# The attention's output projection gathered behind the eight SSD groups, with its gates kept in the product's buffer

### What does this kernel compute?

```python
proj = x @ lp['w_in']                     # gates | z | xBC | dt | q_a | kv_a
g_ssm, g_mla = jnp.split(jax.nn.sigmoid(gate_pre + lp['b_gate']), 2, axis=-1)
...
yh, s_fin = _ssd(xh, dt, a, bm, cm, s0, chunk)       # 8 groups of 4 heads
yh = yh + xh * lp['d_skip'].reshape(SSM_GROUPS, HEADS_PER_GROUP, 1)
yg = (yh.reshape(bsz, L, D_INNER) * jax.nn.silu(z)).reshape(bsz, L, SSM_GROUPS, D_INNER // SSM_GROUPS)
yg = _rmsnorm(yg).reshape(bsz, L, D_INNER) * lp['ssm_norm_g']
y_ssm = yg @ lp['w_ssm_proj']
...
o = _mla_attend(q_nope, q_pe, ckv_all, kpe_all, lp['w_uk'], lp['w_uv'], pos, k_pos)
y_mla = o @ lp['w_mla_proj']              # 2048 -> 1024: the sixteen chunks "m"
mix = (g_ssm * y_ssm + g_mla * y_mla) @ lp['w_out']
```

### Which lines change?

The sixteen chunks of the attention's projection leave the groups: all stand behind group 7, in one row. In the groups, the chunk of the next group's z takes the place that it had in groups 0 and 1. The four passes of o_low, of which groups 1 and 2 did two each, become one in each of the groups 3 to 6. The gate of the projection is no longer written to a ring of three tiles (tm) but to the buffer mixm, where the gated product later overwrites it.

```diff
@@ -101,9 +101,7 @@
         names += [("v", i, 0), ("v", i, 1), *x[5:7]]
     for g in range(GROUPS):
         names += [("z", 2 * g), ("z", 2 * g + 1), ("gs", g), ("gm", g)]
-        if g >= 2:
-            names += [("m", g - 2, 0), ("m", g - 2, 1)]
-    names += [("m", g, k) for g in range(GROUPS - 2, GROUPS) for k in range(2)]
+    names += [("m", g, k) for g in range(GROUPS) for k in range(2)]
     names += [("s", b, k) for k in range(2) for b in range(4)]
     names += [("s", b, k) for b in range(4, KB) for k in range(2)]
     names += [("o", b) for b in range(KB)] + [("u", b) for b in range(FB)]
@@ -271,7 +269,6 @@
         sqs = after("sqs", [P, 2, T])
         yt = after("yt", [P, 2, T])
         rstd = after("rstd", [P, 2, T])
-        tm = after("tm", [P, 3, T])
         mixt = after("mixt", [P, 2, T])
 
 
@@ -767,8 +764,8 @@
             pe.wait_ge(acum_split, 2)
             decay_rows(0)
             for g in range(GROUPS):
-                if g not in (1, 2):
-                    dense(("z", 2 * g), open_turn(("z", 2 * g)))
+                if g == 0:
+                    dense(("z", 0), open_turn(("z", 0)))
                 pe.wait_ge(silu_done, XB + GROUPS + g + 1)
                 tokens(g, 0)
                 cb_products(g)
@@ -779,21 +776,13 @@
                 dense(("gm", g), open_turn(("gm", g)))
                 outputs(g)
                 states(g)
-                if g >= 2:
-                    if g == 2:
-                        pe.wait_ge(o_lo, ROUNDS // 2)
-                    out = open_turn(("m", g - 2, 0))
-                    dense(("m", g - 2, 0), out, o_rows, 0, True, False)
                 if g + 1 < GROUPS:
                     decay_rows(g + 1)
-                if g >= 2:
-                    if g == 2:
-                        pe.wait_ge(o_lo, ROUNDS)
-                    dense(("m", g - 2, 1), out, o_rows, 8, False, True)
-                else:
+                if g + 1 < GROUPS:
                     dense(("z", 2 * g + 2), open_turn(("z", 2 * g + 2)))
                 square_sums(g)
-            for g in range(GROUPS - 2, GROUPS):
+            pe.wait_ge(o_lo, ROUNDS)
+            for g in range(GROUPS):
                 out = open_turn(("m", g, 0))
                 dense(("m", g, 0), out, o_rows, 0, True, False)
                 dense(("m", g, 1), out, o_rows, 8, False, True)
@@ -1161,16 +1150,12 @@
                 if g < 2:
                     o_high(3 * g)
                 ahead(("gm", g))
-                gate(("gm", g), tm[:, g % 3, :], KB + g)
+                gate(("gm", g), mixm[:, g, :], KB + g)
                 if g == 0:
                     o_high(1)
-                if g >= 2:
-                    ahead(("m", g - 2, 0))
                 squares(g)
                 if g:
                     norm_high(g - 1)
-                if g >= 2:
-                    ahead(("m", g - 2, 1))
                 if g + 1 < GROUPS:
                     sample_decays(g + 1)
 
@@ -1179,12 +1164,13 @@
                 act.wait_ge(mix_t, b + 1)
                 act.activation(mix_h[:, b, :], mixt[:, b % 2, :], ACT.Identity, scale=0.5).then_inc(mix_hi, 1)
 
-            ahead(("m", GROUPS - 2, 0))
-            root(GROUPS - 1)
-            ahead(("m", GROUPS - 2, 1))
-            ahead(("m", GROUPS - 1, 0))
-            norm_high(GROUPS - 1)
-            ahead(("m", GROUPS - 1, 1))
+            for g in range(GROUPS):
+                ahead(("m", g, 0))
+                if g == 0:
+                    root(GROUPS - 1)
+                ahead(("m", g, 1))
+                if g == 0:
+                    norm_high(GROUPS - 1)
             ahead(("s", 0, 0))
             ahead(("s", 1, 0))
             ahead(("s", 2, 0))
@@ -1620,7 +1606,7 @@
             def mla_gated(g):
                 wait_used(dve, ("m", g, 1))
                 wait_evac(dve, ("gm", g))
-                stt(mixm[:, g, :], tm[:, g % 3, :], 1.0, acc_of(("m", g, 0))[:, 0:T], ALU.add, ALU.mult
+                stt(mixm[:, g, :], mixm[:, g, :], 1.0, acc_of(("m", g, 0))[:, 0:T], ALU.add, ALU.mult
                     ).then_inc(acc_sem(("m", g, 0)), 1)
 
             wait_used(dve, att_last)
@@ -1628,18 +1614,14 @@
             conv(CB - 1)
             for g in range(GROUPS):
                 ahead(("z", 2 * g))
-                if g >= 3:
-                    mla_gated(g - 3)
                 tokens(g, 0)
                 ending(g, 0)
-                if g == 1:
-                    o_low(0)
                 ahead(("z", 2 * g + 1))
                 products(g)
                 tokens(g, 1)
                 ending(g, 1)
-                if 1 <= g <= 2:
-                    o_low(g)
+                if 3 <= g < 3 + ROUNDS:
+                    o_low(g - 3)
                 ahead(("gs", g))
                 tokens(g, 2)
                 ending(g, 2)
@@ -1649,30 +1631,25 @@
                 ahead(("gm", g))
                 gated(g)
                 end_state(g)
-                if g == 2:
-                    o_low(3)
                 square_add(g)
-                if g >= 2:
-                    ahead(("m", g - 2, 0))
                 if g:
                     normed(g - 1)
                 if g + 1 < GROUPS:
                     decay_log(g + 1)
-                if g >= 2:
-                    ahead(("m", g - 2, 1))
                 if g:
                     norm_low(g - 1)
 
 
-            ahead(("m", GROUPS - 2, 0))
-            mla_gated(GROUPS - 3)
-            inverse_root(GROUPS - 1)
-            ahead(("m", GROUPS - 2, 1))
-            normed(GROUPS - 1)
-            ahead(("m", GROUPS - 1, 0))
-            mla_gated(GROUPS - 2)
-            norm_low(GROUPS - 1)
-            ahead(("m", GROUPS - 1, 1))
+            for g in range(GROUPS):
+                ahead(("m", g, 0))
+                if g == 0:
+                    inverse_root(GROUPS - 1)
+                else:
+                    mla_gated(g - 1)
+                ahead(("m", g, 1))
+                if g == 0:
+                    normed(GROUPS - 1)
+                    norm_low(GROUPS - 1)
             ahead(("s", 0, 0))
             mla_gated(GROUPS - 1)
             ahead(("s", 1, 0))
```

### Where does the old version spend its time?

How to read it: one execution, slowest core, us unless ns; L and a number is a source line. 1 busy time by engine, 2 the same in 40 slices (tenths; PEclk the granted TensorE clock), 3 DMA queues, 4 the chain that set the end, 5 groups by cost and what they waited for, 6 DMA issues and landing times.

```text
span 833.8 us, 15669 instructions
## 1 busy us (share of the span) xinstructions
PE 804.9 (97%) x6347; PEld 766.3 (92%) x6347; DVE 585.2 (70%) x971; ACT 478.3 (57%) x828; POOL 85.5 (10%) x170
## 2 busy tenths in 40 slices
PE   5999999999999999989999999999999999999994
PEld 5988999999899899878999999999999999999993
DVE  5896946746746748789888797566678877754554
ACT  5784845745655657754556554434457887734332
POOL 0223112111111011000000000000000000001113
PEclk9999999999999999999999999999999999999998
DMA  7457435335335234324444443655455455555531
GB/s 297 147 176 278 127 128 152 103 127 159 120 104 176 81 114 130 120 96 125 134 134 133 133 132 123 199 186 176 153 160 165 156 168 162 163 166 163 167 127 57
DMA packets 34087, 123.30 MB, mean 148 GB/s; under 512 B 4192, under 2 KB 4336, under 8 KB 33760
## 3 DMA queue, kind: packets, MB, share of 16 engines
q1 hardware_dynamic: 30816, 110.67, 41.6%
q0 software_dynamic: 3008, 10.98, 3.7%
q10 hardware_dynamic: 192, 0.66, 0.2%
HBM read 118.26 MB, written 4.04 MB: 147 GB/s over the span
## 4 chain that ended last, share of the span: by engine, by line
PE 83%; DVE 8%; ACT 4%; DMA 2%; issue 2%; ACTq 0%; DVEq 0%
PE ps_acc L425 15%; PE ps_acc L426 15%; PE ps_acc L427 14%; PE ps_row L426 3%; PE ps_row L427 3%; PE ps_row L425 3%; PE ps_cb L426 2%; PE ps_tr L426 2%; PE ps_tr L427 2%; PE ps_cb L427 2%; PE ps_tr L425 2%; PE ps_cb L425 2%; DMA wraw<-in_wst 2%; DVE wlo L1286 2%; ACT whi L894 1%
## 5 line engine op out<-in xcount | busy, mean ns | idle before, releaser
L1286 DVE TENSOR_TENSOR wlo<-wraw,whi 128x1024 fp32r<-128x1024 f32 x204 | 248.3, 1218 | 181.3 <-ACT whi L894 181.0
L894 ACT CAST whi<-wraw 128x1024 fp32r<-128x1024 f32 x204 | 213.3, 1046 | 129.2 <-DMA wraw<-in_wst 128.4
L425 PE MATMUL ps_acc<-xh,whi 128*128 128x288 f32 x576 | 176.6, 307 | 9.5 <-DVE wlo L1286 8.4
L426 PE MATMUL ps_acc<-xl,whi 128*128 128x288 f32 x576 | 170.5, 296 | 0.0
L427 PE MATMUL ps_acc<-xh,wlo 128*128 128x288 f32 x576 | 170.3, 296 | 0.0
L425 PEld LDWEIGHTS ps_acc<-xh,whi 128*128 128x128 f32 x576 | 108.9, 189 | 18.4 <-DVE wlo L1286 8.4
L426 PEld LDWEIGHTS ps_acc<-xl,whi 128*128 128x128 f32 x576 | 108.9, 189 | 0.4
L427 PEld LDWEIGHTS ps_acc<-xh,wlo 128*128 128x128 f32 x576 | 108.8, 189 | 0.0
L1343 DVE SCALAR_TENSOR_TENSOR cv<-xp,vec,cv 128x292 f32<-128x292 f32 x96 | 50.1, 522 | 7.3 <-ACT cv L959 4.9
L425 PE MATMUL ps_acc<-o_h,whi 128*128 128x288 f32 x128 | 39.0, 305 | 0.0
L427 PE MATMUL ps_acc<-o_h,wlo 128*128 128x288 f32 x128 | 37.7, 294 | 0.0
(11 more groups left out here) (437 smaller groups left out, 2269.3 us busy)
## 6 DMA issues: line engine op xcount, KB each, us to landing
wraw<-in_wst SPq DMA_DIRECT2D x204, 512.0 KB, 3.5
side<-in_ukT POOLq DMA_DIRECT2D x8, 256.0 KB, 3.6
side_v<-in_ukT POOLq DMA_DIRECT2D x8, 256.0 KB, 2.9
out_ssm<-s_out POOLq DMA_DIRECT2D x8, 256.0 KB, 2.5
x<-in_xT SPq DMA_DIRECT2D x2, 576.0 KB, 4.8
ax<-in_xT POOLq DMA_DIRECT2D x1, 1152.0 KB, 7.0
out_y<-d SPq DMA_DIRECT2D x4, 288.0 KB, 2.1
ckvT<-in_cacheT POOLq DMA_DIRECT2D x1, 1024.0 KB, 8.2
```

Source lines behind the costliest of these rows:

```text
L425: pe.matmul(out, w, mh, start=first, stop=False)
L426: pe.matmul(out, w, ml, start=False, stop=False)
L894: act.copy(whi[:, s % RING, :], wraw[:, s % RING, :]).then_inc(split_hi, 1)
L1286: tt(wlo[:, s % RING, :], wraw[:, s % RING, :], whi[:, s % RING, :].bitcast(F32), ALU.subtract).then_inc(split_lo, 1)
```

### How long did it take before?

| what | value |
|---|---|
| time, median of 3 runs | 837.26 us (836.7 to 837.28) |
| profiled execution: its own time | 836.0 us |
| profiled execution: span | 833.8 us |
| TensorE matmul busy | 804.9 us (97%) |
| VectorE busy | 585.2 us (70%) |
| ScalarE busy | 478.3 us (57%) |
| granted TensorE clock over the span | 0.996 |
| share of TensorE in the chain that ended last | 83% |

### What was predicted before the run?

The prediction took TensorE to bound the kernel around the change. 32 us of moved chunks plus 2 us idle minus 13.5 us saved in the groups gave about +20 us, 857.5 us, range 850 to 862.

### Did it help?

New time over old: 1.0245, so slower.

The kernel after takes 856.85 us (median of 4 runs, 855.7 to 858.49); the kernel before took 836.98 us in 4 runs. The ratio is 1.0245, 95% interval 1.0233 to 1.0257: 2.45% slower. The profiled execution took 856.09 us, its span is 853.2 us, 19.4 us more than that of the kernel before (833.8 us).

The account below looks back on a forecast made before the run.

Parts of the forecast that it names:

- A group with four chunks takes 24.4 us, not TensorE's 20.2, because the kernel before had one such group.: SSD groups without projection chunks: the stretch from group 1's to group 2's first gating read took 24.41 us, not 20.2.
- About 13.5 us saved in the groups, 13 in groups 2 to 7 and 0.5 in group 1.: SSD groups: groups 2 to 7 shrink from 26.5 to about 24.2 us, together about 13; group 1 by 0.5.
- Ten chunks anew behind the groups, 32 us, and 2 us idle where nothing covers the last squares.: After the last gating: ten more projection chunks add 32 us; uncovered squares after group 7 leave about 2 us more idle.
- The other engines do not fit into 20.2 us.: Four-chunk groups: a serial loop over VectorE, ScalarE and TensorE needs longer than TensorE's 20.2 us.
- The strongest way to another outcome: the loop runs at TensorE's 20.2 us, about 836 us.: SSD groups: serial loop reaches 20.2 us, kernel about 836 us, not slower; chances: faster 0.02, within 0.2% 0.03.

### Why was the prediction right?

The main cause of the measured outcome: ten of the sixteen projection chunks had stood inside the SSD groups and filled time in which TensorE would otherwise wait for VectorE and ScalarE; the other six stood behind the last gating already. (In the gating of a group VectorE reads the group's outputs and multiplies them by the gate of z.) Moved out, the ten cost 3.2 us each, while the groups shrank by far less. Between the gating of group 0 and that of group 7 the time fell by 13.37 us (180.38 to 167.01); behind it, up to the SSD projection, it rose by 33.33 us (21.24 to 54.57). Of the 19.96 us that these two stretches grew together, 16.41 us are idle time of TensorE: in the groups it rose from 5.92 to 20.72 us, behind them from 0.00 to 1.61 us. The other 3.55 us are busy time of the same matmuls, which took a little longer with more waits between them (20.75 us in group 4, 20.24 us in the same group of a run with fewer waits, told below) and longest in the one group at a lower clock (22.01 us). That is the loss: the profiled span grew by 19.4 us, the median time by 19.9 us (836.98 to 856.85 us).

- *A group with four chunks takes 24.4 us, not TensorE's 20.2, because the kernel before had one such group.* Right: groups 3 to 6, in each of which VectorE also makes the low part of a quarter of o (one pass), took 24.41 to 24.43 us. For groups 2 and 7, without such a pass, 23.5 was forecast; they took 23.66 and 23.25. The prediction read a stretch that already ran in the new form instead of adding up busy times.
- *About 13.5 us saved in the groups, 13 in groups 2 to 7 and 0.5 in group 1.* Measured 13.37: 12.60 and 0.77. The sentence has groups 2 to 7 shrink from 26.5 to 24.2 us, which would be 13.8; group 2 was the four-chunk stretch itself and fell only from 24.41 to 23.66 us, and the five others gave 11.85.
- *Ten chunks anew behind the groups, 32 us, and 2 us idle where nothing covers the last squares.* 33.33 together, 1.61 of it idle; a chunk took 3.19 us. (32 + 2 - 13.5 is 20.5, which the sum rounds to 20.)
- *The other engines do not fit into 20.2 us.* The outcome was right, but the reason was too coarse. The sum of their work nearly fits; its order doesn't. VectorE was busy 20.7 of 24.4 us and stood 3.56 us in one wait for the high part of a weight chunk, which ScalarE made only after the square root of the group before, a gate of z and two table loads (loads of the function tables of these two). With that high part put straight behind the exponentials a group took 23.08 us and the kernel 848.36; with the root moved behind the gates of z too, 21.57 and 839.23 us (ratio to before 1.0031, 1.0021 to 1.0041), at the same amount of work. So most of the loss hangs on the order on ScalarE, an engine busy for 13 us of a group; the prediction had named this chain, but not that it could be shortened without taking work away.
- *The strongest way to another outcome: the loop runs at TensorE's 20.2 us, about 836 us.* It didn't happen, and the reason it rested on, less VectorE work in the groups, wasn't the one that counted: VectorE's work did fall from 22.1 to 20.7 us a group, and the group still took 24.4. The order with both moves came within 1.4 us a group of 20.2, with as much work for VectorE (20.8 us).

That the gate waits in the buffer of the product plays no part: with this alone changed the kernel took 836.5 us beside 836.54. Nor does TensorE's work in the groups set their period: in the changed kernel one group ran at a clock of 0.93, had 22.01 us of TensorE work instead of about 20.75, and took 24.41 us like its neighbours; and with both moves on ScalarE all of TensorE's work fitted into 21.57 us. Leaving out seven of eight blocks of one chunk in each of seven groups gave 857.6 us, but proves less by itself, since TensorE's clock fell to 0.86 of full speed and its busy time stayed near 20.2 us a group.

The Trainium skill says on its page "Perfetto Trace Analysis", section "Optimization Strategy", that a kernel whose most-contended engine changes over time may gain by interleaving these regimes. The two kernels agree: interleaved, TensorE idled 5.92 us in the groups, and separated 20.72.

Still open are two things. Whether the order on ScalarE would also gain something in the kernel before wasn't tried; its TensorE was full in groups 4 to 7 and idle for 5.92 us in groups 1 to 3, so by removing waits there it could give at most that (an estimate from these rows). And the change moved the passes over o too, from groups 1 and 2 to groups 3 to 6, and no run moved them alone. The groups with a pass took 24.4 us and those without 23.66 and 23.25, about 1 us more for each of four groups, against the 1.5 us by which groups 1 and 2 became shorter; by this estimate 2 to 3 us of the loss may be theirs.

### What carries over to other kernels?

Independent work of the bounding engine that lies between the steps of a serial chain can cost much less there than elsewhere: here taking ten chunks out shortened the groups by 13.4 us and lengthened what follows them by 33.3 us. Before gathering such work, look in the trace for a stretch that already runs without it, and take that period instead of a sum of busy times. Where a period is longer than every engine's work in it, look for an instruction that another engine waits for and that stands in an in-order queue behind work it doesn't need. Moving it up adds no work, but it delays what it passes: the first move here took away VectorE's wait of 3.56 us and made one of TensorE grow from 0.3 to 1.2 us, which the second move took away.

### What did the runs show of the hardware that wasn't expected?

TensorE's clock fell in one of the seven thinner groups. In the kernel after, group 5's granted clock was 0.61 from 438 to 442 us, most of that stretch at the lower level of 1.2 GHz instead of 2.4, with matmuls 0.24 us apart instead of 0.13, after four microseconds in which TensorE was busy for 2.34:

```profile
434.00:438.00 4.00, 2.34 (x16) 1.87 (x15) 3.97 (x14) 3.89 (x5) 0.23 (x1) 1.00 0.73 213
438.00:442.00 4.00, 4.00 (x21) 3.84 (x20) 1.89 (x4) 3.95 (x5) 0.00 (x0) 0.61 0.01 2
```

In group 4 it had been busy for 2.35 us from 409 to 413 us, and the clock stayed at 1.00 in the four microseconds behind; what made the difference isn't shown. With seven blocks less per group the clock fell in every group (0.85 or 0.86 over each); group 4:

```profile
412.00:415.00 3.00, 0.37 (x2) 0.40 (x3) 2.97 (x11) 2.97 (x5) 0.00 (x0) 0.62 0.63 249
415.00:418.00 3.00, 3.00 (x13) 2.53 (x12) 2.36 (x5) 2.97 (x4) 0.00 (x0) 0.50 0.00 0
```

13 matmuls in 3.00 us at 0.50, against 26 in 3.00 us later in that group at 1.00. The period stayed at 24.40 us, so the lower clock cost nothing here. It also means that leaving work out wasn't a clean way to lighten TensorE in this kernel.

A table load took 1.28 us on ScalarE, and the instruction behind it began 1.30 us after the load did (414.54 to 415.84 us in the kernel after). The Trainium skill, "ScalarE: Activation LUTs", section "What ACT_TABLE_LOAD costs", gives the same 1283 ns, and beside it a drain of about 1380 ns; no such gap stands around the loads in the groups of this trace, the instruction ahead of this one having ended at 414.53 us.
